# First projections in the order of the blocks of x, and the loads ahead of them in one queue

### What is the reference?

```python
m = silu(cvec) @ w_mod + b_mod
shift, scale, gate = split(m, 3)
h = rmsnorm(x, norm_gain) * (1.0 + scale) + shift
gq, gk, gv, lr_f, lr_b, dq, dk, dv, gate_h = split(h @ w_in, PROJ_SIZES)
o_gla, s_f, s_b = gla_bidirectional(gq, gk, gv, g_f, g_b, s0_f, s0_b)   # g from lr_f, lr_b
o_diff = diff_attention(rope(dq), concat(cache_k, rope(dk)), concat(cache_v, dv), lam)
x = x + gate * merge_heads(o_gla, o_diff, gate_h, ...)                   # norms, silu(gate_h), @ w_out
y = rmsnorm(x, final_gain)
```

### What was edited?

Block 0 is projected as soon as it is ready: `gq`, `ab` 0 to 3 and `gv` 0 to 3 come ahead of the statistics of block 1, and likewise block 1's projections ahead of block 2's. The second and third blocks of x, the values' weights (`load_weights(0)`), constants and masks go through the one GpSimd queue in a given order, and x's first block moves ahead of the small loads in SyncE's queue. Two of the eight chunks of squares move from ScalarE to VectorE; `xn` is cut into eight chunks, and ScalarE's part of `h` and the matmuls wait for single chunks; in blocks 1 and 2 ScalarE makes chunks 0 to 5 of `h` and VectorE two. A memset supplies the ones of `st`.

```diff
     o += [("sq", 0), ("st", 0), ("rs", 0), ("xn", 0)] + [("md", nb) for nb in range(4)] + [("mt",), ("h", 0)]
-    o += [("sq", 1), ("st", 1), ("rs", 1), ("xn", 1), ("h", 1)]
...
-    main = [("gq", 0, 0), ("gq", 1, 0)] + [("ab", T) for T in range(4)] + [("gq", 0, 1), ("gq", 1, 1)]
-    main += [("ab", T) for T in range(4, 8)] + [("gv", T) for T in range(8)]
+    main = [("gq", 0, 0), ("gq", 1, 0)] + [("ab", T) for T in range(4)] + [("gv", T) for T in range(4)]
+    main += [("gq", 0, 1), ("gq", 1, 1)] + [("ab", T) for T in range(4, 8)] + [("gv", T) for T in range(4, 8)]
     main += [("ab", T) for T in range(8, 12)] + [("gv", T) for T in range(8, 12)]
...
-        if it == ("gv", 1):
-            late.setdefault(n, []).append(("sq", 2))
-        if it == ("gv", 3):
-            late.setdefault(n, []).extend([("st", 2), ("rs", 2), ("xn", 2)])
-        if it == ("gv", 5):
-            late.setdefault(n, []).append(("h", 2))
...
+    late = {("gv", 1): [("sq", 1)], ("gv", 3): [("st", 1), ("rs", 1), ("xn", 1), ("h", 1)],
+            ("gv", 4): [("sq", 2)], ("gv", 6): [("st", 2), ("rs", 2), ("xn", 2)], ("gv", 7): [("h", 2)]}
...
+        H_ACT = [(0, 3, 6), (0, 1, 2, 3, 4, 5), (0, 1, 2, 3, 4, 5)]
+        H_DONE = [(3, 5), (9, 7), (15, 9)]
...
             def tm(it, wb, c0, n, T):
-                h_ready(T // 4)
                 for kc in range(8):
+                    h_chunk(P, T // 4, kc)
...
+                        k1 = 4 + 2 * hf
+                        a.activation(out=sqb[b % 2][:, hf * 4:k1, :], in_=xu[b][:, hf * 4:k1, :], func=AF.Square).then_inc(sem("sqA"), 1)
...
-                    for hf in range(2):
-                        x_ = xu[b][:, hf * 4:(hf + 1) * 4, :]
-                        V.wait_ge(sem("sq"), 2 * b + hf + 1)
-                        v.tensor_tensor(out=x_, in0=x_, in1=rstd[b % 2].unsqueeze(1).to_broadcast([128, 4, 512]), op=ALU.mult).then_inc(sem("xn"), 1)
+                    V.wait_ge(sem("sqA"), 2 * b + 2)
+                    for kc in range(8):
+                        v.tensor_tensor(out=xu[b][:, kc, :], in0=xu[b][:, kc, :], in1=rstd[b % 2], op=ALU.mult).then_inc(sem("xn"), 1)
...
-            p.dma_start(out=constb, in_=const_d).then_inc(sem("d_const"), 16)
-            p.dma_start(out=maskb, in_=mask_d).then_inc(sem("d_const"), 16)
...
+            p.memset(onesb, 1.0).then_inc(sem("onesb"), 1)
             for nb in range(4):
                 wview = wmod_d[:, nb * 512:(nb + 1) * 512].rearrange("(k p) n -> p k n", p=128)
                 p.dma_start(out=wmb[nb], in_=wview).then_inc(sem("d_wm%d" % nb), 16)
             p.dma_start(out=wAB[:, :, 0:512], in_=win_d[:, 0:512].rearrange("(k p) n -> p k n", p=128)).then_inc(sem("d_wAB"), 16)
             p.dma_start(out=wAB[:, :, 512:544], in_=wlr_d.rearrange("p (k n) -> p k n", k=8)).then_inc(sem("d_wAB"), 16)
+            p.dma_start(out=constb, in_=const_d).then_inc(sem("d_const"), 16)
             load_weights(0)
+            load_x(1)
+            p.dma_start(out=maskb, in_=mask_d).then_inc(sem("d_maskb"), 16)
             p.dma_start(out=wal, in_=wal_d).then_inc(sem("d_wal"), 16)
             p.dma_start(out=walo, in_=walo_d).then_inc(sem("d_wal"), 16)
+
+            h_done(G_, 0)
+            load_x(2)
             load_weights(1)
             load_weights(2)
...
+            for hf in range(2):
+                q.dma_start(out=xu[0][:, hf * 4:(hf + 1) * 4, :], in_=xT_v[:, hf * 4:(hf + 1) * 4, 0:512]).then_inc(sem("d_x0%d" % hf), 16)
...
-            for b in range(2):
-                if b == 1:
-
-                    S_.wait_ge(sem("d_wm2"), 16)
-                for hf in range(2):
-                    q.dma_start(out=xu[b][:, hf * 4:(hf + 1) * 4, :], in_=xT_v[:, hf * 4:(hf + 1) * 4, b * 512:(b + 1) * 512]).then_inc(sem("d_x%d%d" % (b, hf)), 16)
+            S_.wait_ge(sem("d_wAB"), 32)
...
-            S_.wait_ge(sem("hA"), 3)
-            S_.wait_ge(sem("hD"), 5)
-            for hf in range(2):
-                q.dma_start(out=xu[2][:, hf * 4:(hf + 1) * 4, :], in_=xT_v[:, hf * 4:(hf + 1) * 4, 2 * 512:3 * 512]).then_inc(sem("d_x2%d" % hf), 16)
```

More of the change, by code:

```diff
@@ L105, in work_order @@
     o += [("sq", 0), ("st", 0), ("rs", 0), ("xn", 0)] + [("md", nb) for nb in range(4)] + [("mt",), ("h", 0)]
-    o += [("sq", 1), ("st", 1), ("rs", 1), ("xn", 1), ("h", 1)]
-    main = [("gq", 0, 0), ("gq", 1, 0)] + [("ab", T) for T in range(4)] + [("gq", 0, 1), ("gq", 1, 1)]
-    main += [("ab", T) for T in range(4, 8)] + [("gv", T) for T in range(8)]
+    main = [("gq", 0, 0), ("gq", 1, 0)] + [("ab", T) for T in range(4)] + [("gv", T) for T in range(4)]
+    main += [("gq", 0, 1), ("gq", 1, 1)] + [("ab", T) for T in range(4, 8)] + [("gv", T) for T in range(4, 8)]
     main += [("ab", T) for T in range(8, 12)] + [("gv", T) for T in range(8, 12)]
[L112 to L118, removed]
-        if it == ("gv", 1):
-            late.setdefault(n, []).append(("sq", 2))
-        if it == ("gv", 3):
-            late.setdefault(n, []).extend([("st", 2), ("rs", 2), ("xn", 2)])
-        if it == ("gv", 5):
-            late.setdefault(n, []).append(("h", 2))
-        o += [it] + late.get(n, [])
+    late = {("gv", 1): [("sq", 1)], ("gv", 3): [("st", 1), ("rs", 1), ("xn", 1), ("h", 1)],
+            ("gv", 4): [("sq", 2)], ("gv", 6): [("st", 2), ("rs", 2), ("xn", 2)], ("gv", 7): [("h", 2)]}
+    for T in range(12):
+        after = main[main.index(("ab", T)) + 2]
+        if T < 6:
+            late.setdefault(after, []).insert(0, ("tr", T))
+        if T % 2:
+            late.setdefault(after, []).insert(0, ("lr", T // 2))
+    for it in main:
+        o += [it] + late.get(it, [])
     main, pend = [], []
@@ L324, in build_program @@
         epsb = z0.take([128, 1], F32)
+        onesb = z0.take([128, 128], BF16)
         mhalf = z0.take([128, 4], F32)
@@ L451, in build_program, with h_chunk, h_done @@
         xu = [xu0, xu1, xu0]
+        H_ACT = [(0, 3, 6), (0, 1, 2, 3, 4, 5), (0, 1, 2, 3, 4, 5)]
+        H_DONE = [(3, 5), (9, 7), (15, 9)]
+        def h_chunk(e, blk, kc):
+            if kc in H_ACT[blk]:
+                e.wait_ge(sem("hA"), (H_DONE[blk - 1][0] if blk else 0) + H_ACT[blk].index(kc) + 1)
+            else:
+                e.wait_ge(sem("hD"), (H_DONE[blk - 1][1] if blk else 0) + [c_ for c_ in range(8) if c_ not in H_ACT[blk]].index(kc) + 1)
+        def h_done(e, blk):
+            e.wait_ge(sem("hA"), H_DONE[blk][0])
+            e.wait_ge(sem("hD"), H_DONE[blk][1])
         OWN = [(0, 512), (512, 256)]
@@ L511, in mm @@
                 return nc.tensor.matmul(out, lhsT=lhsT, rhs=rhs, start=start, stop=stop)
-            def h_ready(blk):
-                P.wait_ge(sem("hA"), 3 * (blk + 1))
-                P.wait_ge(sem("hD"), 5 * (blk + 1))
             def fm(it, wb, c0, ranges):
@@ L519, in fm @@
                     for ri, (t0, nt) in enumerate(ranges):
-                        h_ready((t0 + nt - 1) // 512)
+                        h_chunk(P, (t0 + nt - 1) // 512, kc)
                         ins = mm(psb(it, ri)[:, 0:nt], wb[:, kc, c0:c0 + 128], hT[t0 // 512][:, kc, t0 % 512:t0 % 512 + nt],
@@ L539, in pe @@
                     b = it[1]
-                    P.wait_ge(sem("d_const"), 32)
+                    P.wait_ge(sem("onesb"), 1)
                     for kc in range(8):
-                        P.wait_ge(sem("sq"), 2 * b + kc // 4 + 1)
-                        ins = mm(psb(it), constb[:, C_ONES:C_ONES + 128], sqb[b % 2][:, kc, :], kc == 0, kc == 7)
+                        P.wait_ge(sem("sqD" if kc >= 6 else "sqA"), b + 1 if kc >= 6 else 2 * b + kc // 4 + 1)
+                        ins = mm(psb(it), onesb, sqb[b % 2][:, kc, :], kc == 0, kc == 7)
                     ins.then_inc(MM[it][0], 1)
@@ L569, in pe @@
                 elif k == "tr":
+                    P.wait_ge(sem("d_const"), 16)
                     P.wait_ge(*EV[("ab", it[1])])
@@ L626, in pe @@
                     else:
+                        P.wait_ge(sem("d_maskb"), 16)
                         for g_ in range(u, 9):
@@ L784, in act @@
             a = nc.scalar
-            A.wait_ge(sem("d_small"), 64)
+            A.wait_ge(sem("d_small"), 48)
             a.activation(out=cs, in_=cvT, func=AF.Silu).then_inc(sem("cs"), 1)
@@ L797, in act @@
                         A.wait_ge(sem("d_x%d%d" % (b, hf)), 16)
-                        a.activation(out=sqb[b % 2][:, hf * 4:(hf + 1) * 4, :], in_=xu[b][:, hf * 4:(hf + 1) * 4, :],
-                                     func=AF.Square).then_inc(sem("sq"), 1)
+                        k1 = 4 + 2 * hf
+                        a.activation(out=sqb[b % 2][:, hf * 4:k1, :], in_=xu[b][:, hf * 4:k1, :], func=AF.Square).then_inc(sem("sqA"), 1)
                 elif k == "rs":
@@ L806, in act @@
                     if b >= 2:
-                        A.wait_ge(sem("xn"), 2 * (b - 1))
+                        A.wait_ge(sem("xn"), 8 * (b - 1))
```

(61 more changed lines are left out.)

### What does the profiler show before the change?

One profiled execution on the slowest core, in us unless ns is written; L12 is line 12 of the kernel. 1 busy time (PEld: TensorE's weight loads), 2 busy tenths in 40 slices (PEclk: granted clock), 3 DMA queues, 4 the chain that ended last, 5 costly groups with the idle time before them and its releaser, 6 DMA issues.

```text
span 324.5 us, 4982 instructions; the slowest of 8 cores (313.8 to 324.5 us)
## 1 busy us (share of the span) xinstructions
PE 230.7 (71%) x1629; PEld 117.5 (36%) x1629; DVE 165.0 (51%) x280; ACT 133.0 (41%) x217; POOL 86.9 (27%) x110
## 2 busy tenths in 40 slices
PE   0024112249997999998895999998988989589830
PEld 0002110016643545453343444444434444344410
DVE  0000512294419523474398857746786166755764
ACT  0124004322273126544383317263743764951511
POOL 8400000000000011233349554271554130421213
PEclk9999999999999899999798679999999599969985
DMA  8899999999900008540054019190952932401313
GB/s 71 157 252 169 142 218 229 226 181 221 166 15 0 2 2 130 72 91 34 33 114 83 34 20 202 39 161 15 218 97 37 161 63 70 191 3 63 134 66 129
DMA packets 27550, 35.00 MB, mean 108 GB/s; under 512 B 4671, under 2 KB 20994, under 8 KB 27524
## 3 DMA queue, kind: packets, MB, share of 16 engines
q0 software_dynamic: 19744, 17.33, 38.4%
q1 hardware_dynamic: 7780, 17.34, 17.6%
HBM read 46.22 MB, written 5.77 MB: 160 GB/s over the span
## 4 chain that ended last, share of the span: by engine, by line
PE 49%; DMA 16%; DVE 13%; issue 9%; ACT 6%; POOL 5%; DVEq 1%; ACTq 0%; POOLq 0%; SPq 0%
PE psb L511 47%; DMA arena<-wmod 10%; DMA arena<-xT 6%; PE psb L759 2%; DVE arena L967 1%; POOL arena L1314 1%; DVE arena L989 1%; DVE arena L1121 1%; DVE arena L1218 1%; POOL arena L1291 1%; DVE arena L1234 1%; DVE arena L1239 1%; DVE arena L1244 1%; DVE arena L1172 1%; ACT arena L950 1%
## 5 line engine op out<-in xcount | busy, mean ns | idle before, releaser
L511 PE MATMUL psb<-arena 128*128 128x512 bf16 (+8 forms) x1373 | 213.8, 315 | 77.3 <-ACT arena L798 37.4
L511 PEld LDWEIGHTS psb<-arena 128*128 128x128 bf16 (+3 forms) x1373 | 102.0, 103 | 182.3 <-issue 115.5
L967 DVE TENSOR_TENSOR arena<-arena 128x2048 f32<-128x2048 f32 x6 | 13.5, 2289 | 49.4 <-ACT arena L808 49.4
L941 ACT ACTIVATE arena<-psb 128x1024 bf16<-128x1024 f32 x32 | 32.2, 1032 | 14.1 <-PE psb L511 14.1
L1257 POOL DMA_DIRECT2D arena<-win x6 | 5.4, 910 | 113.6 <-PE psb L511 113.6
L759 PE MATMUL psb<-arena 128*128 128x129 bf16 x256 | 21.6, 232 | 4.6 <-ACT arena L941 2.7
L1284 POOL TENSOR_TENSOR arena<-arena 128x512 bf16<-128x512 f32 (+1 forms) x12 | 13.7, 1158 | 26.1 <-DVE arena L1076 26.1
L759 PEld LDWEIGHTS psb<-arena 128*128 128x128 bf16 x256 | 16.0, 103 | 12.3 <-issue 12.3
L1304 POOL TENSOR_TENSOR arena<-arena 128x512 f32<-128x512 f32 x12 | 16.1, 1349 | 15.2 <-DVE arena L1095 15.2
L798 ACT ACTIVATE arena<-arena 128x2048 bf16<-128x2048 f32 x6 | 11.3, 1908 | 16.7 <-DMA arena<-xT 16.7
L862 ACT CAST arena<-psb 128x512 bf16<-128x512 f32 x12 | 7.2, 597 | 23.0 <-PE psb L511 23.0
(11 more groups left out here) (105 smaller groups left out, 221.4 us busy)
## 6 DMA issues: line engine op xcount, KB each, us to landing
arena<-win POOLq DMA_DIRECT2D x7, 1024.0 KB, 55.7
arena<-wmod POOLq DMA_DIRECT2D x6, 1024.0 KB, 24.2
arena<-xT SPq DMA_DIRECT2D x6, 1024.0 KB, 17.0
arena<-xtm SPq DMA_DIRECT2D x6, 512.0 KB, 3.5
arena<-wout POOLq DMA_DIRECT2D x2, 1024.0 KB, 13.8
yp<-arena SPq DMA_DIRECT2D x4, 512.0 KB, 3.0
ndk<-arena SPq DMA_DIRECT2D x4, 256.0 KB, 2.4
ndv<-arena SPq DMA_DIRECT2D x4, 256.0 KB, 3.3
```

The source lines that it names most:

```text
L511: return nc.tensor.matmul(out, lhsT=lhsT, rhs=rhs, start=start, stop=stop)
L941: a.activation(out=E[n % 4], in_=psb2(it), func=AF.Exp, scale=SCALE_ATT).then_inc(EV[it][0], 1)
L967: v.tensor_tensor(out=x_, in0=x_, in1=rstd[b % 2].unsqueeze(1).to_broadcast([128, 4, 512]), op=ALU.mult).then_inc(sem("xn"), 1)
```

### How fast was the old version?

| what | before |
|---|---|
| median of 3 runs | 324.5 us (323.59 to 325.02) |
| the profiled execution | 325.67 us |
| span of its slowest core (core 3) | 324.5 us (cores 313.8 to 324.5) |
| granted TensorE clock, mean of a core | 0.935 to 0.959 |
| TensorE matmuls busy | 230.7 us (71%) |
| VectorE, ScalarE, GpSimd busy | 165.0, 133.0, 86.9 us |
| chain that ended last | TensorE 49%, DMA 16%, VectorE 13%, issue 9% |

### What was predicted before the run?

Up to about 90 us the kernel was taken as bound by its loads. A gain of 8.5 us, less 2.7 for slow matmuls, with about 1 from weights already there, gave 7 us: 317.5 us, range 312.5 to 322.

### Did it help?

Run time went down by 1.3%.

| | before | after |
|---|---|---|
| median of 20 runs of each | 325.49 us (323.59 to 337.09) | 325.61 us (318.93 to 344.86) |
| ratio after to before | | 0.9871, 95% interval 0.9829 to 0.9913 |
| the profiled execution, span of its slowest core | 325.67, 324.5 us | 325.51, 324.3 us |
| spans of the eight cores, mean | 319.0 us | 319.7 us |
| mean granted TensorE clock of a core | 0.935 to 0.959 | 0.913 to 0.932 |

The ratio leaves out executions more than 1.5% over the fastest of their kernel, which in the changed kernel are 16 of the 20; over all of them the medians are the same. In a second set of runs (the last experiment) the changed kernel took 324.73 us against 326.19, ratio 0.9971 (0.9934 to 1.0008), an interval that includes no gain. So the gain is not settled: 1.3% by the four quickest executions, 0.3% in the second set, nothing by the medians of the 20.

What follows compares the result with a forecast made beforehand.

Steps and rivals of the forecast that it cites:

- What ended the wait before: TensorE's start at 69.11 us: the first projection weights' landing at 68.7 ends the wait, not the second block's statistics.
- forecast was 50.5: Landing of the first projection weights without x's later blocks (15.2 us) and constants and masks (3 us) ahead: 50.5 us.
- Block 0's projections until block 1 of x lands, near 68 us, and TensorE held until about 77: After the early start: some 18 us of block 0's projections, then block 1's statistics, normalisation and modulation hold TensorE.
- The 77: Time in us until which block 1's statistics, normalisation and modulation hold TensorE, 9.5 us or slightly less after x's landing.
- one queue alone moving its bytes 20% slower than two: Loads: block 1 of x lands near 80 us, TensorE idles twice, time 328 us; slower in all had chance 0.06.
- Block 1's projections in 14 us, block 2's first tile ending near 98 us: Block 1's projections, with block 2's statistics, take 14 us; block 2's first tile ends near 98 instead of 106.5 us.
- 0.6 us instead of 8.5: The 8.5 is the forecast gain in us at the end of block 2's first tile, before slow matmuls are subtracted.
- the 14: Forecast time in us of block 1's projections together with the statistics of block 2.
- One more spell of slow matmuls, 2.7 us: One more idle stretch of TensorE brings slow matmuls behind it, costing some 2.7 us more than full pace.
- 7 us passed on to the end, 317.5 us: The stage's 7 us gain reaches the kernel's end, since TensorE carries the chain afterwards; time 317.5 us.

Runs made afterwards that it cites:

- the last experiment: The changed kernel run again unmodified, beside a version with block 2's statistics earlier: 324.73 us against 326.19 for the kernel before, ratio 0.9971.

### Why was the prediction right or wrong?

Here a block is 512 tokens of x, a chunk is one of the eight parts of 128 features in which a normalised block reaches TensorE, and the mark is the start of the first copy of a query projection on ScalarE, behind the changed stage. Times at start and mark are means of the eight cores.

**The main cause.** The change trades one long wait at the start for two short chains inside the projections. The first projection starts 18.6 us earlier (67.5 to 48.9 us), since the weights no longer queue behind two blocks of x. But from there to the mark it takes 70.0 us instead of 50.5, so that nothing is left there in the traced execution; of the whole time 1.3% is gained by the four quickest of 20 executions, 0.3% in a second set of runs, nothing by the medians. TensorE is idle 12.7 us of this stretch instead of 2.4 and busy 57.3 instead of 48.1 us, 1.7 of it with block 1's sums and the rest with matmuls at the lower clock. The new order of work, run with the loads as before so that no load holds it, made the stretch 14.8 us longer and the kernel 4.6% slower: each block's statistics are listed behind the previous block's projections, and their chain of squares, sums, root, normalisation and chunks is exposed. The other 4.7 us are the wait for the values' weights (3.4 us) and slower matmuls behind it. With the order of work as before, and the new loads and pieces kept, the stretch took 50.6 us as before the change, and the time was the same (1.0001). So neither half of the change alone brings a gain.

**What ended the wait before.** The prediction held that the first projection waited for its weights, which landed at 68.7 us, and not for the statistics that the trace names. Right: with two blocks of x, constants and masks out of the way they landed at 48.0; forecast was 50.5. It took the cost of a megabyte of weights and of x from their queues' shares, 7.4 and 3.8 us, and that bore out. The Trainium skill says ("DMA: Bandwidth & Descriptors", Queues, rings and completion order) that a DMA engine takes turns between the queues it has work for; by that rule x in a queue of its own passes weights that were issued long before, and the traces agree: issued at 7.24, landed at 68.7.

**Block 0's projections until block 1 of x lands, near 68 us, and TensorE held until about 77.** The landing was right: x was there at 67 to 70 us on the cores. But no wait stood in this part of the sum, and TensorE waited 3.4 us for the values' weights, which landed at 60.1 to 64.7 us. The 77 holds for block 1's first chunk alone, whose matmul began at 76.5 us as the mean of the cores (78.0 on the slowest); the last chunk came about 4 us later. What the prediction named as the likeliest way to be slower, one queue alone moving its bytes 20% slower than two, did not come about: the loads were done at 90 to 94 us, where before it was 88 to 93.

**Block 1's projections in 14 us, block 2's first tile ending near 98 us.** This is the step that failed. From its first chunk to the wait ahead of block 2 the block took 20.6 us, and the tile ended at 103.6 against 104.2 before: 0.6 us instead of 8.5. Three things make most of the 6.6 us over the forecast. The row from which the 14 was taken had 33.3 us for two blocks, of which 18 went to block 0, so some 15 were left. The chunks come 0.7 us apart, so the first five steps take 3.6 us, where matmuls of this width follow each other every 0.11 us when their data is there; that is 3 us, and the sum had nothing for it. And the granted clock was low, 0.64 from 80 to 90 us on the slowest core, with 49 matmuls where 76 had run before: with the waits filled and the clock at 1.00 the block took 19.0 us, 1.6 less. Ahead of block 2 the same chain stands once more, 1.7 us of wait and 3.5 us for chunks.

**One more spell of slow matmuls, 2.7 us.** The mechanism was right and the term mis-sized. Behind each of the two chains every core has a spell at half the clock, of 3.4 to 10.2 us, and five of eight have another behind the wait for the values' weights; before, five cores had one of 3.4 us. What is missing from the full clock between 60 and 110 us grew from 1.1 to 8.5 us. Not all of it holds the work up: with the three waits filled by matmuls that nothing uses the clock stayed at 1.00, the way from block 1's first chunk to the mark took 40.1 us instead of 43.3 to 43.4, and the kernel took 319.1 us where the kernel before took 324.4 in the same set (the changed one 324.7 against 326.2). The Trainium skill says ("TensorE: Matmul & The Clock Gate", HAM oscillation — how this bites in real kernels) that waits let TensorE fall back to half clock and that each return is paid for again; the traces agree, with 0.83 as the clock of the stage after and 0.98 before.

**7 us passed on to the end, 317.5 us.** The stage passed on nothing: the mark came 0.9 us later in the first trace and 0.2 earlier in the second. The direction holds by the ratio, 0.9871, which is 4.2 us of 325.5, under the 7 forecast, and it rests on four of 20 executions; the median of all, 325.6 us, lies outside the forecast range. That the ratio puts the time at 321.3 us, inside the range, is luck and not the sum's merit. The sum also counted the pieces in which the chain now runs as a help of unstated size: they are worth 3.0 to 4.4 us, without which the kernel would be 1.5% slower than before. What the stage gains does get to the end: with block 2's statistics one or two tiles earlier in the list the mark came 2.3 us earlier and the time fell by 1% against the changed kernel beside it.

What stays open: why some executions of the changed kernel take 319 and most 325 us. Both traces are of the longer ones, and no trace of a 319 us execution is at hand. The landing of the values' weights, which moves the mark of a core between 114.1 and 122.6 us within one trace, is a candidate that no run here isolates.

### What carries over to other kernels?

Starting an engine earlier is worth only what it doesn't wait for later: before reordering, put the chain that the old wait covered into the new order and see what work covers it there. Where a chain hands over its result in pieces, count the pace of the pieces too, and not only the wait for the first. In lists that every engine walks in order, an item's place also sets when its first link can begin; with the loads as before, data lay in SBUF while its squares stood behind two tiles of other work. Count each new wait of TensorE with the slow matmuls behind it, and where a wait can't be removed, try what filling it brings.

### What did the runs show of the hardware?

- Matmuls that come one at a time did not bring the clock back: on the slowest core of the changed kernel each of 256 columns took 0.37 us and came every 0.7 us from 78 to 82 us, and the clock was at its full level again only at 87.2 us, 9.2 us behind the end of the wait (6.7 to 9.2 us on the eight cores); the granted clock from 80 to 90 us was 0.64, with TensorE busy 9.03 of these 10 us. With the block in one piece, its matmuls without gaps from 83.0 us on, it was back at 88.0, 5 us behind a wait of 8.8 us (3.5 to 5.1 us on the eight cores). With the waits filled by matmuls and two more against zeros in each gap it was 1.00 throughout.
- The granted clock in the windows misses the first slow spell. Before the change weight loads came 0.43 us apart from 69 to 74.5 us, twice the later distance, and the changed kernel's from 48.3 to 53 us alike, while the granted clock of these stretches reads 1.00. The Trainium skill gives ("TensorE: Matmul & The Clock Gate", Wait — 56ns, not 53.3ns?) 426.7 ns from start to start for 512 columns at 1.2 GHz, and these rows agree.
